# Adding squares of two feature blocks on VectorE before the ones-matmul in a feed-forward encoder kernel

### What does this kernel compute?

```python
def rmsnorm(x, g):
    xf = x.astype(jnp.float32)
    y = xf * lax.rsqrt(jnp.mean(xf * xf, axis=-1, keepdims=True) + RMS_EPS)
    return (y * g.astype(jnp.float32)).astype(x.dtype)

def conv_ffn(h, w_up, conv_w, w_down):
    up = dwconv3(h @ w_up, conv_w)              # (B,S,2*2816)
    u, gt = jnp.split(up, 2, axis=-1)
    return (jax.nn.gelu(gt, approximate=True) * u) @ w_down

for i in range(4):
    h = rmsnorm(x, g[0])
    mix = attn_shortconv_mixer(h, ...) if i % 2 == 0 else pool_mixer(h, ...)
    x = x + rmsnorm(mix, g[1])
    y = conv_ffn(rmsnorm(x, g[2]), ffn_w_up[i], ffn_conv_w[i], ffn_w_down[i])
    x = x + rmsnorm(y, g[3])
```

### Which lines change?

For blocks (0, 1), (2, 3) and (4, 5), VectorE adds the squares of the first block to those of the second in bf16, in place, and one pair of matmuls takes the sum where there were two; blocks 6 and 7 stay as they were. This is done for S1 (in all ranges but the last of the kernel), for S2 of the pooling layers and of the first two ranges before layer 2, and for S3. The matmuls, and ScalarE where it writes a buffer again, now wait for VectorE's sum. VectorE's sums for S1 stand in its down-projection program, those for S3 there too but in the pooling chain, and those for S2 beneath the up-projection.

```diff
+PAIRED = (0, 2, 4)
@@ pe_down
-                    if d == 1 and hf == 0:
+                    if d == 2 and hf == 0:
                         self.take([2 * p, 2 * p + 1], s1)
@@ pe_s1
-        pe.wait_ge(self.act_done, ("sqa", li, r, d, hf))
+        if d in PAIRED:
+            return
+        if d - 1 in PAIRED:
+            pe.wait_ge(self.vec_done, ("sqap", li, r, d, hf))
+        else:
+            pe.wait_ge(self.act_done, ("sqa", li, r, d, hf))
         ins = pe.mm(self.part(self.banks(("S1", li, r)), n, hf), self.ones[:, :], self.sqa[j % 4][:, 0:halves(n)[hf]],
-                    d == 0, d == 7)
+                    d == 1, d == 7)
@@ pe_pool_chain (pe_norm_chain likewise for r < 2)
+            if d in PAIRED:
+                continue
...
-            pe.wait_ge(self.act_done, ("sq2", li, r, d))
+            if d - 1 in PAIRED:
+                pe.wait_ge(self.vec_done, ("sq2p", li, r, d))
+            else:
+                pe.wait_ge(self.act_done, ("sq2", li, r, d))
@@ pe_s3, called for product i - 1 right after the matmuls of product i
-        self.pe.wait_ge(self.act_done, ("sq3", li, r, i))
+        if i in PAIRED:
+            return
+        if i - 1 in PAIRED:
+            self.pe.wait_ge(self.vec_done, ("sqbp", li, r, i))
+        else:
+            self.pe.wait_ge(self.act_done, ("sq3", li, r, i))
@@ act_down
                 if j >= 4:
-                    act.wait_ge(self.mm_done, ("s1a", li, r, j - 4))
+                    if d - 2 in PAIRED:
+                        act.wait_ge(self.vec_done, ("sqap", li, r, d - 1, hf))
+                    else:
+                        act.wait_ge(self.mm_done, ("s1a", li, r, j - 4))
@@ act_pool_chain
-            if i > 1:
+            if i - 2 in PAIRED:
+                act.wait_ge(self.vec_done, ("sqbp", li, r, i - 1))
+            elif i > 1:
                 act.wait_ge(self.mm_done, ("sqb", li, r, 3, i - 2))
@@ vec_down
         for d in range(NCH):
             self.now = FF[li, r] + 22 + d
+            if d - 2 in PAIRED:
+                self.vec_sqa_pair(li, r, d - 1, 1)
             self.side.run(self.now + 0.4)
+            if d - 1 in PAIRED:
+                self.vec_sqa_pair(li, r, d, 0)
             self.side.run(self.now + 0.9)
+
+    def vec_sqa_pair(self, li, r, d, hf):
+        m = halves(RNG[li][r + 1] - RNG[li][r])[hf]
+        j = 2 * d + hf
+        t = self.sqa[j % 4][:, 0:m]
+        self.dv.wait_ge(self.act_done, ("sqa", li, r, d - 1, hf))
+        self.dv.wait_ge(self.act_done, ("sqa", li, r, d, hf))
+        self.vdid(self.dv.tt(t, t, self.sqa[(j - 2) % 4][:, 0:m], ALU.add), ("sqap", li, r, d, hf))
@@ new, added beside vec_pool_chain and vec_norm_chain (r < 2)
+    def vec_sq2_pairs(self, li, r, a, b, base):
+        for d in PAIRED:
+            yield from self.side.until(base + 5.2 + d)
+            self.dv.wait_ge(self.act_done, ("sq2", li, r, d))
+            self.dv.wait_ge(self.act_done, ("sq2", li, r, d + 1))
+            t = self.h(d + 1, a, b)
+            self.vdid(self.dv.tt(t, t, self.h(d, a, b), ALU.add), ("sq2p", li, r, d + 1))
@@ vec_pool_chain, after the last pooled block
         yield from self.side.until(base + 22.85)
         self.vec_fin(li, r, 5, self.sbw, 16, self.hf[1], 16, self.pool_done, ("win", li, r, 5, 2))
-        yield from self.side.until(base + 26.35)
         a, b = POOLED[r], POOLED[r + 1]
         n = b - a
+        for i in PAIRED:
+            yield from self.side.until(base + PY_T[i + 1] + 0.1)
+            dve.wait_ge(self.act_done, ("sq3", li, r, i))
+            dve.wait_ge(self.act_done, ("sq3", li, r, i + 1))
+            t = self.sqb[(i + 1) % 2][:, 0:n]
+            self.vdid(dve.tt(t, t, self.sqb[i % 2][:, 0:n], ALU.add), ("sqbp", li, r, i + 1))
+        yield from self.side.until(base + 26.35)
```

More of the change, by code:

```diff
@@ L728, in pe_s1_end, with pe_sum_sq @@
         self.pe_s1(li, r, 7, 1)
-    def pe_sum_sq(self, key, n, d, banks, src, last_key):
+    def pe_sum_sq(self, key, n, d, banks, src, last_key, first=0):
         pe = self.pe
         na, nb = halves(n)
-        pe.mm(self.part(banks, n, 0), self.ones[:, :], src[0], d == 0, d == 7)
-        ins = pe.mm(self.part(banks, n, 1), self.ones[:, :], src[1], d == 0, d == 7)
+        pe.mm(self.part(banks, n, 0), self.ones[:, :], src[0], d == first, d == 7)
+        ins = pe.mm(self.part(banks, n, 1), self.ones[:, :], src[1], d == first, d == 7)
         ins.then_inc(self.mm_done.h, self.mm_done.mark(key, last_key))
@@ L744, in pe_pool_chain @@
             yield from self.side.until(base + 9.3 + 0.29 * d)
-            if d == 0:
+            if d in PAIRED:
+                continue
+            if d == 1:
                 self.take([6, 7], ("S2", li, r))
-            pe.wait_ge(self.act_done, ("sq2", li, r, d))
-            self.pe_sum_sq(("s2", li, r, d), b - a, d, [6, 7], (self.h(d, a, a + na), self.h(d, a + na, b)), ("s2x", li, r, d))
+            if d - 1 in PAIRED:
+                pe.wait_ge(self.vec_done, ("sq2p", li, r, d))
+            else:
+                pe.wait_ge(self.act_done, ("sq2", li, r, d))
+            self.pe_sum_sq(("s2", li, r, d), b - a, d, [6, 7], (self.h(d, a, a + na), self.h(d, a + na, b)), ("s2x", li, r, d), 1)
         a, b = POOLED[r], POOLED[r + 1]
@@ L766, in pe_pool_chain @@
             ins.then_inc(self.mm_done.h, self.mm_done.mark(key))
-            if i == 1:
+            if i == 2:
                 self.take([6, 7], ("S3", li, r))
@@ L781, in pe_s3 @@
         na, nb = halves(n)
-        self.pe.wait_ge(self.act_done, ("sq3", li, r, i))
+        if i in PAIRED:
[4 more added lines that the diff above has]
+            self.pe.wait_ge(self.act_done, ("sq3", li, r, i))
         sq = self.sqb[i % 2]
-        self.pe_sum_sq(("s3", li, r, i), n, i, [6, 7], (sq[:, 0:na], sq[:, na:n]), ("sqb", li, r, 3, i))
+        self.pe_sum_sq(("s3", li, r, i), n, i, [6, 7], (sq[:, 0:na], sq[:, na:n]), ("sqb", li, r, 3, i), 1)
     def pe_norm_chain(self, r, base):
@@ L792, in pe_norm_chain @@
             yield from self.side.until(base + (11.3 + 0.5 * d if r < 2 else 3.5 + 0.1 * d))
-            if d == 0:
+            paired = PAIRED if r < 2 else ()
+            if d in paired:
+                continue
+            if d == len(paired[:1]):
                 self.take([6, 7], ("S2", 2, r))
-            self.pe.wait_ge(self.act_done, ("sq2", 2, r, d))
-            self.pe_sum_sq(("s2", 2, r, d), b - a, d, [6, 7], (self.h(d, a, a + na), self.h(d, a + na, b)), ("s2", 2, r, d))
+            if d - 1 in paired:
+                self.pe.wait_ge(self.vec_done, ("sq2p", 2, r, d))
+            else:
+                self.pe.wait_ge(self.act_done, ("sq2", 2, r, d))
+            self.pe_sum_sq(("s2", 2, r, d), b - a, d, [6, 7], (self.h(d, a, a + na), self.h(d, a + na, b)), ("s2", 2, r, d),
+                           len(paired[:1]))
     def pe_last_chain(self, r, base):
@@ L1682, in vec_x_add @@
         self.vdid(self.dv.two(self.x(d, a, b), self.x(d, a, b), self.ev[d][:, 0:b - a], ALU.add), ("x", li, r, d))
+    def vec_sq2_pairs(self, li, r, a, b, base):
[5 more added lines that the diff above has]
+            self.vdid(self.dv.tt(t, t, self.h(d, a, b), ALU.add), ("sq2p", li, r, d + 1))
     def vec_norm_chain(self, r, base):
+        if r < 2:
+            self.side.add(self.vec_sq2_pairs(2, r, NORMED[r], NORMED[r + 1], base))
         yield from self.vec_xm(1, r, base)
@@ L1764, in vec_pool_chain @@
         dve = self.dv
+        self.side.add(self.vec_sq2_pairs(li, r, PREPOOL[r], PREPOOL[r + 1], base))
         yield from self.vec_xm(li - 1, r, base)
```

### What did one profiled run look like?

The page is one execution under the profiler, slowest core; times in us unless marked ns, Lnnn a source line. Parts: engine busy times, 40 slices in busy tenths (PEclk is TensorE's granted clock), DMA queues, the critical chain, the costliest instruction groups (busy, mean ns, idle before and its releaser), DMA issues.

```text
span 3032.7 us, 44060 instructions; the slowest of 8 cores (3019.4 to 3032.7 us)
## 1 busy us (share of the span) xinstructions
PE 2849.6 (94%) x18520; PEld 1602.7 (53%) x18520; DVE 1909.9 (63%) x2431; ACT 1694.1 (56%) x2209; POOL 1320.7 (44%) x1184
## 2 busy tenths in 40 slices
PE   4999988999999999999978999899999999999998
PEld 1333323666665665666633333256666666566665
DVE  4556655838678584847554565767484867858283
ACT  3677775536555555545446777745455655554343
POOL 4302364617455362525252124575362744635152
PEclk8999999999999999999999999999999999999999
DMA  6211323667566564666612022247574655657685
GB/s 164 44 18 32 63 35 63 107 110 114 96 100 111 87 113 80 109 112 105 114 40 49 11 53 49 42 77 123 98 121 84 113 92 100 109 95 143 108 147 104
DMA packets 74742, 268.12 MB, mean 88 GB/s; under 512 B 7984, under 2 KB 9136, under 8 KB 74544
## 3 DMA queue, kind: packets, MB, share of 16 engines
q0 software_dynamic: 61632, 241.20, 47.6%
q1 hardware_dynamic: 12912, 24.10, 2.6%
HBM read 498.05 MB, written 8.39 MB: 167 GB/s over the span
## 4 chain that ended last, share of the span: by engine, by line
PE 69%; DVE 18%; ACT 6%; POOL 3%; DMA 2%; issue 2%; SPq 0%; DVEq 0%; ACTq 0%; POOLq 0%
PE ps L253 69%; DVE tmp L267 8%; DVE hT L267 3%; DVE at L267 2%; ACT tmp L258 1%; ACT pt L259 1%; DMA xT<-xT 1%; DMA w<-w_up 1%; POOL xT L263 1%; POOL at L263 1%; ACT L259 1%; ACT ps L259 1%; DVE ev L267 1%; ACT ps L258 1%; DVE hf L279 1%
## 5 line engine op out<-in xcount | busy, mean ns | idle before, releaser
L253 PE MATMUL ps<-hT,w 128*128 128x344 bf16 (+3 forms) x9536 | 1537.0, 319 | 40.3 <-DVE tmp L267 10.5
L253 PEld LDWEIGHTS ps<-hT,w 128*128 128x128 bf16 x9536 | 916.3, 98 | 627.6 <-issue 54.9
L267 DVE SCALAR_TENSOR_TENSOR tmp<-ps,prm,tmp 128x682 f32<-128x682 f32 (+4 forms) x1056 | 968.4, 927 | 372.7 <-ACT tmp L258 352.7
L258 ACT ACTIVATE tmp<-ps,prm 128x682 f32<-128x682 f32 (+4 forms) x528 | 436.8, 830 | 603.9 <-PE ps L253 598.5
L253 PE MATMUL ps<-act,w 128*128 128x340 bf16 (+7 forms) x4048 | 624.3, 310 | 19.2 <-DVE act L267 14.9
L259 ACT ACTIVATE pt<-ps,cst 128x1024 bf16<-128x1024 f32 x512 | 539.5, 1112 | 167.7 <-PE ps L253 167.6
L253 PEld LDWEIGHTS ps<-act,w 128*128 128x128 bf16 x4048 | 395.6, 98 | 223.4 <-DVE act L267 16.9
L263 POOL TENSOR_TENSOR act<-tmp,tmp 128x682 bf16<-128x682 f32 (+4 forms) x252 | 413.5, 1641 | 171.0 <-ACT tmp L258 169.5
L299 POOL DMA_DIRECT2D w<-w_up x264 | 152.4, 577 | 438.8 <-PE ps L253 397.2
L258 ACT ACTIVATE sqa<-ps 128x340 bf16<-128x340 f32 (+5 forms) x176 | 80.1, 455 | 355.0 <-PE ps L253 354.9
L258 ACT ACTIVATE tmp<-tmp 128x682 f32<-128x682 f32 (+4 forms) x264 | 201.9, 765 | 27.6 <-DVE tmp L267 27.3
(11 more groups left out here) (122 smaller groups left out, 2327.3 us busy)
## 6 DMA issues: line engine op xcount, KB each, us to landing
w<-w_up POOLq DMA_DIRECT2D x264, 512.0 KB, 5.7
w<-w_dn POOLq DMA_DIRECT2D x92, 704.0 KB, 7.2
w<-w_out POOLq DMA_DIRECT2D x32, 512.0 KB, 5.3
w<-w_in POOLq DMA_DIRECT2D x22, 512.0 KB, 6.6
xT<-xT SPq DMA_DIRECT2D x3, 2048.0 KB, 10.1
cos<-cosT SPq DMA_DIRECT2D x13, 256.0 KB, 3.3
wp<-w_pool POOLq DMA_DIRECT2D x6, 512.0 KB, 6.0
wlate<-w_dn POOLq DMA_DIRECT2D x4, 704.0 KB, 13.9
```

The lines of the kernel that those rows point to most:

```text
L253: return self.ride(self.e.matmul(out, lhsT, rhs, start=start, stop=stop), last)
L258: return self.ride(self.e.activation(out=out, in_=in_, func=func, scale=scale), last)
L267: return self.ride(self.e.scalar_tensor_tensor(out=out, in0=in0, scalar=scalar, in1=in1, op0=op0, op1=op1), last)
```

### What were the times without the change?

| | |
|---|---|
| median of 3 runs | 3037.68 us |
| the profiled execution's own time | 3034.28 us |
| its span on the slowest core | 3032.7 us (all cores 3019.4 to 3032.7) |
| mean granted TensorE clock, by core | 0.977 to 0.981 |
| TensorE (PE) busy | 2849.6 us, 94% |
| VectorE (DVE) busy | 1909.9 us, 63% |
| ScalarE (ACT) busy | 1694.1 us, 56% |
| GpSimd (POOL) busy | 1320.7 us, 44% |
| chain that ended last | PE 69%, DVE 18%, ACT 6%, POOL 3%, DMA 2%, issue 2% |

### Did it help?

New time over old: 1.0023, so close to no change.

The kernel took 3044.62 us (median of 14 runs, lowest 3038.15), the ratio to the kernel before is 1.0023 with a 95% interval of 1.0013 to 1.0033: slower by 0.23%, some 7 us.

A forecast was written before the change was run, and what follows sets the result against it. TensorE was taken to bound the kernel where the change acts. From 3034.3 us profiled, minus 22.7 removed, plus 18 stall, 5 clock and 2 for S2's sums gave 3036.6, stated as 3036 us, range 3017 to 3056.

The forecast's parts named there:

- 22.7 us of removed matmuls: Feed-forward on TensorE: six ones-matmuls fewer per sum, 66 from S1, 48 from S2, 36 from S3, 150 in all.
- 18 for one late sum: Pooled ranges: TensorE stands about 3 us in each of 6 for VectorE's sum behind the last pooled block, 18 us.
- 5 of lower clock: Near the six new TensorE gaps: half of a possible 1.7 us clock loss per range, 5 us over the six.
- 2 for S2's sums: S2's 8 ranges: sums put busy VectorE behind TensorE for a while; PSUM buffers and slacker stretch absorb most, 2 us left.
- The clocks of 0.83 and 1.00: Earlier clock readings near TensorE gaps: 0.83 in ten microseconds, 1.7 us lost, but also 1.00 with 1.7 us idle.
- should come off the end whole: Down-projection: all 66 S1 matmuls removed shorten the kernel fully, since VectorE is otherwise idle in most of it.
- the 0.87 that served as an upper bound: VectorE's sum of the first two pooled products: at most 0.87 us, so ready at about 797.1 us, an estimate.
- The slower case: Pooled ranges: late sums also hold ScalarE's evictions and the clock falls at every gap, 15 us more each, 3125 us.

### Why was the prediction wrong?

The prediction set 22.7 us of removed matmuls against 25 us of new cost: 18 for one late sum, 5 of lower clock and 2 for S2's sums. It started from the 3034.3 us of the profiled execution, so its sum of 3036.6 us, stated as 3036, is 2.3 us more than that execution and yet a little less than the 3037.68 us known as the median of before. The measured 3044.62 us lies in its range of 3017 to 3056, but the change is a slowdown of 0.23% (0.13 to 0.33%), some 7 us.

The main cause of the outcome: VectorE's first sum of two pooled products stands behind the pooled blocks in VectorE's program, so TensorE, which works in order, stands for it in each of the six pooled ranges, 18.4 us in all on the slowest core, and behind most of the stalls its clock drops from 2.4 to 1.2 GHz for a while. With that one sum moved ahead, and all else of the change kept, the kernel took 0.9935 of the time of before (0.9911 to 0.9959), 20 us less; with the pooled products' sums (S3) as before and the rest of the change kept, 0.9940.

Step by step:

- The count and the price of what is removed held: 150 matmuls, forecast at 0.151 us each and worth 0.147, 22.1 us for 22.7. The eight up-projections with a paired S2 got shorter by 7.0 us and the five plain down-projections by 4.4 us, which is 0.147 us a matmul. The Trainium skill ("TensorE: Matmul & The Clock Gate", section "Wait — 56ns, not 53.3ns?") has a matmul of N columns cost N / 2.4 GHz plus about 2.5 ns in a dense stream, by which 340 columns take 144 ns, an estimate. The trace agrees: where TensorE is busy throughout it does 139 matmuls of about 340 columns in 20.00 us, 144 ns each. The forecast's 22 in 3.33 us came to more because the trace shows each matmul with 0.31 us, overlapping the next, and the last one counts whole.
- The stall for the late sum was found, with its cause, and sized right in all: 18 us forecast, 18.4 us on the slowest core and 17.3 as mean of the cores. That the six add up so well was luck in part: the forecast read 3 us from the first range and took it for all, and by range the means are 2.3 to 3.5 us, 3.5 in the first.
- The step that failed is the clock, taken as half of 1.7 us a range, "5 us over the six". With the stall there but TensorE kept busy in it by matmuls whose results are thrown away, the time fell from 1.0023 to 0.9995 of before: the clock's share is about 8.5 us (4 to 13 by the intervals). The traces say the same: in the six pooled down-projections 16.2 us more stand at 1.2 GHz instead of 2.4, worth 8.1. The kernel with the busy stall has 32.0 us at the lower clock there, 5.1 fewer than the kernel before, so up to 2.5 us of its gain may be a loss that was there already. The clocks of 0.83 and 1.00 that the forecast went by stood in windows with 2.1 and 1.7 us of idle time in ten; the new gaps are 1.2 to 3.7 us long and come on top of the 34.3 us of idle time that the six stretches had already.
- A term was left out: that the 66 matmuls of S1 "should come off the end whole" is not so in the pooled ranges. There TensorE comes earlier to an old wait, that ahead of S4, since matmuls of S1 ahead of it are gone, and waits longer: 16.7 us over six ranges for 14.6, in every kernel with S1 paired, so 2.1 us are given back. What is removed ahead of the new stall is given back there in the same way: with S1 paired and without, the stall ended 116.5 us behind the start of the down-projections (sum of six), and TensorE stood 17.3 us with S1 paired and 13.8 without.
- The 2 us for S2's sums were not needed. In the fullest stretch VectorE was busy 19.68 of 20 us after the change and TensorE lost nothing (us, busy and count of PE, PEld, DVE, ACT, POOL, clock, DMA share, GB/s):

```profile
700.00:720.00 20.00, 20.00 (x139) 13.27 (x137) 19.68 (x25) 13.17 (x18) 16.27 (x14) 1.00 0.65 111
```

The sums took 0.51 us for 680 columns and 0.34 for 340, not the 0.87 that served as an upper bound; from 340 to 680 columns the time grows by 0.18 us, 0.52 ns a column. The Trainium skill ("VectorE: DVE Perf Modes", section "The perf-mode tier table") has an add of two bf16 tensors in SBUF run at twice the rate of one in fp32. The trace agrees as far as it goes: VectorE's fp32 operation of another kind on two SBUF operands takes 0.16 us for 2 columns and 0.87 for 680, 1.05 ns a column.

With the measured sizes the sum is 22.1 us removed against 17.3 of stall, 8.1 to 8.5 of clock and 2.1 of longer wait ahead of S4: 5.4 to 5.8 us more than before, of the 7.9 by which the cores' mean span grew. The slower case, six ranges losing 15 us more each, adds up to 3126 us and not the 3125 stated; nothing like it came.

How far the two halves of the change explain the whole is open in one point. With only S1 and S2 paired the kernel took 18.1 us less (mean span of the cores), with only S3 paired 16.4 us more, and with all paired 7.9 us more instead of 1.7 less. Of the 9.6 us between, 3.5 are the longer stall. The clock could give the other 6.1 and more (146.8 us at the lower level, where the two kernels would give 129.2: 17.6 us, worth 8.8), but that figure rests on one execution of each, and two kernels without the stall, the one with S1 and S2 paired and the one with the sum moved ahead, differed by 11 us of it in the pooled stretches (25.6 and 36.7). So it is not settled, and the 8.1 us above carry the same doubt; the run with the busy stall does not rest on it.

### What carries over to other kernels?

When work is moved to an engine that is idle on average, look for the operations that stand ahead of it in that engine's program at the moment when the consumer asks; here one 0.5 us sum in each of six ranges cost 27 us (1.0023 against 0.9935) for standing five to eight operations too late. Price a new gap of TensorE as the gap plus what its clock loses behind it, here about half as much again, and expect that part of the work removed just ahead of an existing wait turns into wait.

### What did the runs show of the hardware?

VectorE's operations with two SBUF operands end no sooner than the sum of two tensors that GpSimd is running. In the first pooled range of the kernel after, GpSimd's sums run from 786.42 to 788.30 and from 788.38 to 790.20:

```profile
786.42 1.88 POOL L264 TENSOR_TENSOR sa<-sb 128x684 f32<-128x684 f32 x1 [2.78 <-DVE hT L268]
788.38 1.82 POOL L264 TENSOR_TENSOR sb<-sa 128x680 f32<-128x680 f32 x1
```

```profile
787.15 1.87 DVE L268 SCALAR_TENSOR_TENSOR tmp<-tmp 128x680 f32<-128x680 f32 x1
789.06 1.16 DVE L268 SCALAR_TENSOR_TENSOR tmp<-tmp,prm 128x2 f32<-128x2 f32 x1
```

An operation on two columns takes 1.16 us there and 0.16 us at 792.84, where GpSimd is idle; one of 680 columns takes 1.87 and 0.87. The two waits, about 1 us each, are part of VectorE's lateness for the sum. This is what the Trainium skill ("SBUF — State Buffer", section "SBUF: two separate sides") says of the port pair that VectorE and GpSimd share: it is "an exclusive lock, not a bandwidth split", which an operation of VectorE with two SBUF inputs needs too. The trace agrees in the two places shown. Over the whole trace of this core, 93 operations of VectorE with two SBUF operands start while GpSimd has at least 0.3 us of an operation left; 89 of them end no sooner than it, and the other four stand beneath an operation of GpSimd on one tensor and a scalar. Of VectorE's operations that read or write PSUM, 394 of 692 that start so end sooner. The sum of pooled products took 1.19 us instead of 0.51 where it was moved ahead into such a place, and that cost TensorE nothing, as it asked for the sum 3.5 us later.
